# Four warm-up matmuls of ones instead of ten ahead of the first projection of a decoder layer on eight cores

## The chip, the cores and the metric

One Trainium2 chip, eight NeuronCores in two dies (cores 0 to 3 and 4 to 7). All eight cores run the same program, each on its own 128 of the 1024 tokens, and they exchange nothing while it runs. The metric is the device time of the slowest core in microseconds. Profiles come from one execution; each core's span runs from its first to its last instruction.

## The reference, cut to what matters

```python
h    = rms_norm(x, attn_norm_w)                     # x: 1 x 1024 x 1024, float32
proj = einsum('bsd,de->bse', h, w_in)               # 1024 -> 2304 columns
q, k, v, bg, cg, u = split(proj)                    # 8x64, 2x64, 2x64, 512, 512, 512
attn = sliding_window_attention(rms_norm(q), rms_norm(k), v, sinks)   # window 128
conv = bg * causal_dwconv3(cg * u, conv_mix_w)
mix  = concat([rms_norm(attn), rms_norm(conv)])
x    = x + einsum('bse,ed->bsd', mix, w_out)        # 1024 -> 1024
up   = causal_dwconv3(einsum('bsd,df->bsf', rms_norm(x), w_up), ffn_conv_w)   # 1024 -> 5632
g, uu = split(up)
x    = x + einsum('bsf,fd->bsd', silu(g) * uu, w_down)                # 2816 -> 1024
```

All matrices are float32 and are read once by every core.

## The kernel before, in words

Every core keeps the features on the partitions and the tokens on the free axis. It takes 257 tokens (its own 128 and those that the window and the two convolutions look back to) for keys and values, and 130 to 132 tokens for everything else. The work is a hand-written order of instructions for each engine, tied together by semaphores; there is no planner.

The start is this. SyncE's queue issues the loads in a fixed order (L310 to L329): first `x_k_v_first` (517 KB), then three `x_k_v` loads (513 KB each), then the single tiles of `w_in`, the constants and the ring of weight chunks. Each of the four head loads carries one pair of 128-row slices of x and the matching key and value weights. When a pair has landed, VectorE multiplies its two x slices by the norm's gain (`xg`, L763), ScalarE squares them (L390), and TensorE runs `project_kv(i)` (L547): four matmuls of 128x257, two for the keys and two for the values, which add into two PSUM banks over the four pairs. The profile counts each float32 matmul twice, so one pair is 8 records and the stage is 32 records.

Ahead of that stage TensorE runs a loop of matmuls of the tile `ones` by itself (L575). VectorE sets `ones` at the very start (L752). Their results go to the bank `proj_bank(2)` and nobody reads them: the first query projection starts that bank anew. They depend on nothing but the memset.

After the stage TensorE goes through the query projection (L527, with the matmul L582 that sums the squares of x in it), the attention, the gated convolution, the output projection, and then the 44 tiles of `w_up` (again L527) with the matching pieces of `w_down` (L720). All of these run in one fixed order on TensorE, and each waits for its operands by semaphores alone.

Of the kernel before, what the change touches and what calls it, by code (L numbers as in the profile page):

```python
# [86 lines left out]
def build(nc):  # L87
# [8 lines left out]
    with ExitStack() as ctx:  # L96
# [110 lines left out]
        def proj_bank(n):  # L207

            return SC[3] if n == 3 else bank[n if n < 3 else (n - 1) % 3]
# [305 lines left out]
        def _(pe):  # L515
# [55 lines left out]


            pe.wait_ge(ones_set, 1)
            for _ in range(10):
                pe.matmul(proj_bank(2)[:, 0:P], ones[:, :], ones[:, :], start=True, stop=True)  # L575
            for i in range(PAIRS):
                project_kv(i)
# [173 lines left out]
        def _(dve):  # L751
# [179 lines left out]
            def down_rest(f):  # L931

                src, _, _ = loaded(("down", f - f % 2))
                dve.wait_ge(wd_hi_out, f + 1)
                dve.tensor_tensor(wd_lo[:, f % RING, :], src[:, (f % 2) * D:(f % 2 + 1) * D],  # L935
                                  wd_hi[:, f % RING, :].bitcast(F32), ALU.subtract).then_inc(wd_lo_out, 1)
# [111 lines left out]
```

## Time and profile before

| | |
|---|---|
| median of the runs | 207.81 us (207.73 to 207.9, 2 runs) |
| the profiled execution | 207.91 us |
| its span on the slowest core (core 3) | 206.0 us |
| span of the other cores | 205.2 us (core 2), 179.7 to 182.3 us (the other six) |
| mean granted TensorE clock | 0.85 on cores 2 and 3, 0.99 to 1.00 on the others |
| TensorE busy on core 3 | 200.3 us of 206.0 us |

The granted clock is a share of 2.4 GHz. The profile's column for it reads 1.00 up to the first change that was recorded, so at the very start it has to be read together with the pace of the matmuls. A matmul's own duration is longer than the distance between the starts of two neighbours, as they overlap; a count in a stretch of time takes in those that began shortly before it.

### The profile page before, as it was taken

Reading aid. Unit: us, or ns where it says so; the run is one execution under the profiler, and the core shown is the slowest. Engines: PE = TensorE matmul, PEld = TensorE weight load, DVE = VectorE, ACT = ScalarE, POOL = GpSimd, SP = SyncE. Lnnn points to the kernel's source line nnn. Section 1 sums busy time; section 2 is a strip of 40 time slices with the busy share of each in tenths; the row PEclk is TensorE's granted clock in tenths of the full one; section 3 lists DMA queues with packets and bytes.
Section 4 is the critical chain, followed back from the end, with each engine's and each line's share of the span. In section 5 each row is a group of like instructions: output and inputs, shape, how many; then the busy total and the mean of one; then the engine's idle time right before and its main releaser. Section 6 shows DMA issues by size and latency. Waiting matters only on the chain.

```text
span 206.0 us, 3524 instructions; the slowest of 8 cores (179.7 to 206.0 us)
## 1 busy us (share of the span) xinstructions
PE 200.3 (97%) x1361; PEld 189.3 (92%) x1361; DVE 124.1 (60%) x361; ACT 62.7 (30%) x142; POOL 9.6 (5%) x30
## 2 busy tenths in 40 slices
PE   7799999999999999999999999999999999999993
PEld 7589997998899999999999999999999999999992
DVE  0453138683152211999777677666776776888862
ACT  2314341823311224633322332123323321333220
POOL 1000000000300461000000000000000000000000
PEclk9988888888888888888888888888888888999999
DMA  5999999999755299989897849597695959600002
GB/s 152 261 306 325 351 334 348 339 333 331 258 207 204 49 345 293 296 237 344 277 350 269 298 161 366 193 313 301 210 326 202 318 193 375 216 0 0 0 3 102
DMA packets 8223, 50.38 MB, mean 245 GB/s; under 512 B 912, under 2 KB 1296, under 8 KB 2832
## 3 DMA queue, kind: packets, MB, share of 16 engines
q1 hardware_dynamic: 8064, 49.91, 72.1%
q10 hardware_dynamic: 144, 0.26, 0.3%
q8 instruction: 11, 0.18, 0.3%
q14 instruction: 4, 0.03, 0.1%
HBM read 49.64 MB, written 0.52 MB: 244 GB/s over the span
## 4 chain that ended last, share of the span: by engine, by line
PE 94%; DMA 4%; DVE 0%; SPq 0%; DVEq 0%; issue 0%
PE bank L527 69%; PE bank L720 16%; DMA head<-x_k_v 4%; PE bank L547 3%; PE bank L626 1%; PE bank L568 1%; PE bank L557 1%; PE bank L733 0%; PE bank L633 0%; PE bank L608 0%; PE bank L582 0%; DVE prob L954 0%; PE bank L592 0%; SPq L310 0%; PE bank L663 0%; DVE xg L763 0%
## 5 line engine op out<-in xcount | busy, mean ns | idle before, releaser
L527 PEld LDWEIGHTS bank<-xg,ring 128*128 128x128 f32 x960 | 129.3, 216 | 2.8 <-issue 1.0
L527 PE MATMUL bank<-xg,ring 128*128 128x130 f32 (+1 forms) x960 | 130.8, 302 | 0.0
L935 DVE TENSOR_TENSOR wd_lo<-ring,wd_hi 128x1024 fp32r<-128x1024 f32 x22 | 26.8, 1220 | 4.0 <-ACT wd_hi L493 3.9
L923 DVE TENSOR_TENSOR z<-bank,r_f 128x130 f32<-128x130 f32 x44 | 12.9, 292 | 18.9 <-PE bank L527 18.7
L493 ACT ACTIVATE wd_hi<-ring 128x1024 fp32r<-128x1024 f32 x22 | 22.9, 1044 | 0.0
L720 PE MATMUL bank<-wd_hi,act_hi 128*128 128x512 f32 x44 | 20.4, 464 | 0.0
L506 ACT ACTIVATE act_hi<-gated 128x128 fp32r<-128x128 f32 x22 | 6.8, 310 | 43.7 <-DVE gated L944 43.7
L504 ACT ACTIVATE silu_g<-acc_g 128x128 f32<-128x128 f32 x22 | 6.8, 310 | 39.3 <-DVE acc_g L928 39.3
L720 PE MATMUL bank<-wd_lo,act_hi 128*128 128x512 f32 x44 | 18.5, 419 | 0.0
L720 PE MATMUL bank<-wd_hi,act_lo 128*128 128x512 f32 x44 | 18.4, 419 | 0.0
L527 PE MATMUL bank<-mix,ring 128*128 128x130 f32 x128 | 17.4, 308 | 0.0
L527 PEld LDWEIGHTS bank<-mix,ring 128*128 128x128 f32 x128 | 17.2, 223 | 0.0
L928 DVE SCALAR_TENSOR_TENSOR acc_u<-z,coef_sb,acc_u 128x128 f32<-128x128 f32 x44 | 15.5, 352 | 1.6
L928 DVE SCALAR_TENSOR_TENSOR acc_g<-z,coef_sb,acc_g 128x128 f32<-128x128 f32 x44 | 15.5, 352 | 1.6
L720 PEld LDWEIGHTS bank<-wd_hi,act_lo 128*128 128x128 f32 x44 | 9.2, 208 | 1.9
L720 PEld LDWEIGHTS bank<-wd_hi,act_hi 128*128 128x128 f32 x44 | 9.2, 210 | 1.0
L720 PEld LDWEIGHTS bank<-wd_lo,act_hi 128*128 128x128 f32 x44 | 9.2, 209 | 1.0
L547 PE MATMUL bank<-xg,head 128*128 128x257 f32 x32 | 8.0, 408 | 1.4 <-DVE xg L763 1.4
L547 PEld LDWEIGHTS bank<-xg,head 128*128 128x128 f32 x32 | 6.3, 202 | 3.0 <-DMA head<-x_k_v 1.1
L915 DVE TENSOR_TENSOR x<-bank,head 128x130 f32<-128x130 f32 x8 | 2.4, 294 | 9.9 <-PE bank L527 9.9
L944 DVE TENSOR_TENSOR gated<-silu_g,acc_u 128x128 f32<-128x128 f32 x22 | 6.4, 292 | 2.3
L763 DVE TENSOR_SCALAR xg<-head 128x257 f32<-128x257 f32 x8 | 2.5, 352 | 7.5 <-DMA head<-x_k_v_first 4.8
(127 smaller groups left out, 123.4 us busy)
## 6 DMA issues: line engine op xcount, KB each, us to landing
ring<-weights SPq DMA_DIRECT2D x42, 1024.0 KB, 8.3
ring<-single_tiles SPq DMA_DIRECT2D x6, 512.0 KB, 12.5
head<-x_k_v SPq DMA_DIRECT2D x3, 513.0 KB, 8.2
head<-x_k_v_first SPq DMA_DIRECT2D x1, 517.0 KB, 5.1
const_sb<-const SPq DMA_DIRECT2D x1, 256.5 KB, 12.1
out_rows<-prob ACTq DMA_DIRECT2D x1, 256.0 KB, 2.4
out_rows<-prob SPq DMA_DIRECT2D x2, 128.0 KB, 1.9
coef_sb<-coef SPq DMA_DIRECT2D x1, 86.0 KB, 11.0
```

Source lines behind the costliest of these rows:

```text
L493: act.activation(wd_hi[:, f % RING, :], src[:, (f % 2) * D:(f % 2 + 1) * D], ACT.Copy).then_inc(wd_hi_out, 1)
L504: act.activation(silu_g[:, f % 2, :], acc_g[:, f % 2, :], ACT.Silu).then_inc(silu_out, 1)
L506: act.activation(act_hi[:, f % RING, :], gated[:, f % 2, :], ACT.Copy).then_inc(act_hi_out, 1)
L527: mm = pe.matmul(out, w[:, (t * KT + k) * P:(t * KT + k + 1) * P], rhs(k), start=k == 0, stop=k == KT - 1)
L547: mm = pe.matmul(proj_bank(tile)[:, 0:KW], kv_weights(tile, k), xg[:, k, :], start=k == 0, stop=k == KT - 1)
L720: mm = pe.matmul(DOWN[n][:, :], a[:, r, :], w[:, r, cols], start=f == 0 and i == 0, stop=f == NF - 1 and i == 2)
L763: dve.tensor_scalar(xg[:, k, :], x_slice(k), head[:, k:k + 1], None, ALU.mult).then_inc(x_gained, 1)
L915: dve.tensor_tensor(x1[:, m, :], bank[OUT_BANK[m]][:, 0:FW], x_slice(m)[:, F0:KW], ALU.add).then_inc(x1_out, 1)
L923: dve.tensor_tensor(zt, UP[n % len(UP)][:, 0:FW], r_f[:, :], ALU.mult).then_inc(z_out, 1)
L928: dve.scalar_tensor_tensor(acc, zt[:, i:i + OWN], taps[i], acc, ALU.mult, ALU.add).then_inc(ff_chain, 1)
L935: dve.tensor_tensor(wd_lo[:, f % RING, :], src[:, (f % 2) * D:(f % 2 + 1) * D], wd_hi[:, f % RING, :].bitcast(F32), ALU.subtract).then_inc ...
L944: dve.tensor_tensor(gated[:, f % 2, :], silu_g[:, f % 2, :], acc_u[:, f % 2, :], ALU.mult).then_inc(gated_out, 1)
```

## The change

The loop that multiplies `ones` by `ones` runs four times instead of ten. Each pass is two records on TensorE, so 20 records become 8. The order and the number of all other instructions, on TensorE and on the other engines and queues, stay as they are.

```diff
             pe.wait_ge(ones_set, 1)
-            for _ in range(10):
+            for _ in range(4):
                 pe.matmul(proj_bank(2)[:, 0:P], ones[:, :], ones[:, :], start=True, stop=True)
             for i in range(PAIRS):
                 project_kv(i)
```

## Rows read from the trace of the kernel before

**Rows 1.** Cores: span and mean granted clock of each.

```profile
core 0: 182.0 us, clock 0.997
core 1: 179.7 us, clock 1.000
core 2: 205.2 us, clock 0.849
core 3: 206.0 us, clock 0.852
core 4: 181.3 us, clock 1.000
...
core 7: 182.3 us, clock 0.989
```

**Rows 2.** The page: the chain that ended last, shares of core 3's span.

```profile
PE 94%; DMA 4%; DVE 0%; SPq 0%; DVEq 0%; issue 0%
```

**Rows 3.** Timeline of TensorE, core 3: start us, us, what, count, [idle before].

```profile
1.06 4.61 PE L575 MATMUL bank<-ones 128*128 128x128 f32 x20 [1.06 <-DVE ones L752]
6.35 1.97 PE L547 MATMUL bank<-xg,head 128*128 128x257 f32 x8 [0.68 <-DVE xg L763]
9.06 6.06 PE L547 MATMUL bank<-xg,head 128*128 128x257 f32 x24 [0.73 <-DVE xg L763]
14.95 0.71 PE L527 MATMUL bank<-xg,ring 128*128 128x130 f32 x4
```

**Rows 4.** Stretches of TensorE, core 3: length, busy (count), granted clock, DMA share, GB/s.

```profile
9.06:11.50 2.44, 2.44 (x11) 1.00 0.99 301
11.52:14.95 3.43, 3.43 (x15) 0.81 0.95 315
14.95:173.70 158.75, 158.75 (x1098) 0.81 0.83 281
173.75:202.80 29.05, 29.02 (x213) 1.00 0.17 58
```

**Rows 5.** Timeline of VectorE, core 3: the gain for the four pairs.

```profile
5.85 0.62 DVE L763 TENSOR_SCALAR xg<-head 128x257 f32<-128x257 f32 x2 [4.84 <-DMA head<-x_k_v_first]
8.55 0.62 DVE L763 TENSOR_SCALAR xg<-head 128x257 f32<-128x257 f32 x2 [2.09 <-DMA head<-x_k_v]
...
11.78 0.62 DVE L763 TENSOR_SCALAR xg<-head 128x257 f32<-128x257 f32 x2 [0.57 <-DMA head<-x_k_v]
```

**Rows 6.** Stretches of TensorE, core 7.

```profile
1.06:4.20 3.14, 3.14 (x14) 1.00 0.59 161
4.21:5.10 0.89, 0.89 (x7) 1.00 0.90 176
5.20:7.15 1.95, 0.00 (x0) 1.00 0.91 221
7.18:7.78 0.60, 0.60 (x3) 1.00 1.27 376
7.78:11.20 3.42, 3.42 (x10) 0.50 0.97 270
```

**Rows 7.** Stretches of line 547 on core 0.

```profile
5.97:6.88 0.91, 0.91 (x2) 1.00 0.64 203
6.90:8.20 1.30, 1.30 (x7) 1.00 0.99 281
```

**Rows 8.** Stretches of TensorE, core 2.

```profile
6.10:11.70 5.60, 5.54 (x26) 1.00 0.99 306
11.72:173.90 162.18, 162.18 (x1116) 0.81 0.84 284
173.96:201.50 27.54, 27.54 (x203) 1.00 0.11 36
```

**Rows 9.** Timelines at the start of core 1: VectorE's first gain, TensorE's first pair.

```profile
4.58 0.62 DVE L763 TENSOR_SCALAR xg<-head 128x257 f32<-128x257 f32 x2 [3.57 <-DMA head<-x_k_v_first]
5.49 3.64 PE L547 MATMUL bank<-xg,head 128*128 128x257 f32 x16
```

## The prediction

> **What bounds the kernel now.** I read the view of the cores first. The time is that of the slowest core, and cores 2 and 3 stand apart: 205.2 and 206.0 us at a mean granted clock of 0.85, against 179.7 to 182.3 us at 0.99 to 1.00 on the other six [rows 1]. So what happens on cores 2 and 3 is the time. The chain of waits of core 3 is 94% TensorE [rows 2], and the stretches of TensorE show where the clock goes: 1.00 until 11.5 us, 0.81 from there to 173.7 us, 1.00 again to the end [rows 4]; core 2 has the same picture, 0.81 from 11.7 to 173.9 us [rows 8]. In both late stretches of core 3 TensorE is busy without a gap worth a name (158.75 of 158.75 us, 29.02 of 29.05 us [rows 4]). That is the main fact for the sum: once the first query projection has begun at 14.95 us [rows 3], work that TensorE is behind by is never made up, and reaches the end in full.
>
> Then I read the start. The 20 records of ones run from 1.06 to 5.67 us [rows 3]; the first pair of x slices is ready only when VectorE's gain has run at 5.85 us [rows 5], and TensorE begins the key and value stage at 6.35 us [rows 3]. The ones therefore cost core 3 nothing: TensorE waits 0.68 us for data after them. What they do to the clock is seen in their pace, as the clock column reads 1.00 ahead of its first record. On core 7, 14 ones fill 3.14 us (0.22 us each) up to 4.20 us, and the next 7 fill 0.89 us (0.13 us each) [rows 6]: TensorE begins at the lower level (1.2 GHz) and comes to the upper one (2.4 GHz) while it works. On core 0 that comes later: two records of line 547 fill 0.91 us up to 6.88 us, then seven fill 1.30 us [rows 7].
>
> Core 7 also shows what a pause does. Its data came late, so after the ones TensorE sat idle (busy 0.00 in 5.20 to 7.15 us); it began the stage at 1.00, and from 7.78 us the clock was 0.50 for 3.42 us although TensorE was then busy throughout [rows 6].
>
> **The change, part by part.** Removed: 12 of 20 records of ones, at 4.61 / 20 = 0.23 us each [rows 3], 2.8 us of TensorE time. Taken by itself this is worth nothing on core 3, since the records lie ahead of a wait for data that ends at 6.35 us either way. On core 1 the gain was running at 4.58 us and TensorE came to the stage only at 5.49 us [rows 9], so there up to 0.4 us of an earlier start is to be had (4.58 plus half of the pair's 0.62 us, and a hop); that is the bound below zero.
>
> Added: a pause. Eight ones end at about 1.06 + 8 x 0.23 = 2.9 us, and TensorE then stands for 6.35 - 2.9 = 3.4 us, longer than core 7's 2 us. The ones that are left end before the earliest rise that a core shows (4.2 us [rows 6]), so I take the key and value stage to begin at the lower level and the rise to come inside it. How long will TensorE work at the lower level? The nearest rows give both ends: on core 7 it worked from 1.06 to 4.2 us before the rise, 3.1 us; on core 0 from 1.06 to 6.88 us, 5.8 us with a short wait in it [rows 6, 7]. Core 7's later stretch at 0.50 lasted 3.42 us, between them. I take the middle, 4.5 us.
>
> Pace of one record of line 547: at the upper level 2.44 / 11 = 0.222 us (TensorE had been idle ahead of it, so none is carried in); at 0.81 it is 3.43 us for 15 less two that began earlier, 0.264 us [rows 4]; at 0.50, 3.42 us for 10 less two, 0.43 us [rows 6].
>
> Core 3, from 6.35 us: 4.5 us at 0.43 is 10.5 records, to 10.85 us. The other 21.5 at 0.222 take 4.8 us, to 15.6 us. The waits for the later pairs vanish, as the slower TensorE is behind them: the gain of the last pair is done at 12.4 us [rows 5]. Before, the stage ended at 14.95 us. What this comes to depends on the fall to 0.81, which no row explains, so I work it three ways. Before, it came 11.5 - 6.35 = 5.15 us after full pace in the stage.
>
> (a) It follows full pace at that distance (16.0 us) and ends when it did. By 16.0 us the kernel before had done (16.0 - 14.95) x 0.81 = 0.85 us of full-clock work past the stage, the changed one 0.4. It is 0.45 us behind: **+0.5 us**.
> (b) It comes at 16.0 us and lasts as long as before, thus ends 4.5 us later: another 4.5 x 0.19 = 0.85 us: **+1.3 us**.
> (c) It keeps its times, 11.5 to 173.7 us. Then 2.9 records fit between 10.85 and 11.5 us, the last 18.6 take 0.264 us each, and the stage ends at 16.4 us, 1.45 us late at 0.81: **+1.2 us**.
>
> The mean of the three is +1.0 us. With the short stretch of 3.1 us the stage ends where it did, at 14.95 us, and the three give +0.1 to +0.65; with 5.8 us it ends at 16.25 us (17.0 in the third way) and they give +0.9 to +1.95. So the bounds are -0.4 (the earlier start alone) and +1.95. The profiled execution took 207.91 us, 1.9 us around its span and 0.1 over the median; on the median the sum is 207.81 + 1.0 = **208.8 us**. Nothing else moves: the loads are issued by SyncE, which waits for none of these records, and VectorE's and ScalarE's first work waits for the loads alone. Later steps on them (the reading of the banks) come as much later as TensorE.
>
> **Rivals.** The smallest difference that a measurement of this kernel can tell from none is about 2%, 4.2 us.
>
> *Cover* (the slow start is hidden): the head loads set the pace of the stage anyway, as its waits show (0.68 and 0.73 us on core 3 [rows 3]), or the rise comes at once. Then 207.3 to 207.9 us. For it: the waits. Against it: from 9.06 us on, core 3's stage ran without a wait, 24 records.
>
> *Long low stretch*: 5.8 us or more at the lower level on core 2 or 3, with a fall that does not shift in our favour: +1.6 to +2.5, 209.4 to 210.3 us. For it: core 0, whose rise came so late.
>
> *No fall to 0.81* (faster): the fall comes only after dense work at the upper level on cores 2 and 3, 5.15 us of the stage on core 3, and on core 2 a stretch of 5.60 us that is busy for 5.54 [rows 3, 4, 8]. If the later and scattered rises keep the cores from whatever brings it about, every core runs as the other six do: 182.3 us (core 7 [rows 1]) + 1.9 + up to 1.0, so 185 us. Against it: after the stage 190 us of equally dense work follow, in which the cause has every chance to act.
>
> *The fall lasts to the end* (slower): before, 1.00 came back at 173.75 us although TensorE had no pause then. If that return is missed, 29.05 us [rows 4] become 29.05 / 0.81 = 35.9, +6.8 us, and with +1.0 the time is 215.6 us. It decides once 13.6 us of the 29 are lost: (4.2 - 1.0) / (1 / 0.81 - 1). Against it: cores 2 and 3 both have the return, at nearly the same time. The Trainium skill, in "TensorE: Matmul & The Clock Gate", section "Part 1: The HAM clock gate", has such a case: a peak-current limiter that takes a whole die to 13/16 of the clock when a third core of it runs dense matmuls, and holds it while the load lasts. The level of 0.81 agrees with that; the extent does not, as cores 0 and 1 of the same die kept 1.00 [rows 1], and neither does the end, as the load on cores 2 and 3 outlasted it. By that rule the time would be this rival's, 215.6 us.
>
> **How the numbers follow.** Forecast (208.0 to 209.4 us) 0.45; cover 0.17; long low stretch 0.20; no fall 0.13; fall to the end 0.05. The first three lie side by side and hold 0.82, so the range is 207.3 to 210.3 us, and leaves out 0.18. All three lie within 2% of the time before: same 0.82. Faster is the fourth case, 0.13; slower the fifth, 0.05.
>
> **What would show it.** In the profile of the changed kernel: 8 records of ones, ending near 2.9 us; an idle stretch of 2 to 4 us ahead of line 547; the first records of line 547 at 0.43 us instead of 0.22; the first of line 527 on core 3 up to 1.5 us later than 14.95; a fall to 0.81 that has moved by some microseconds or has not, with its end, which tells (a), (b) and (c) apart; everything behind it unchanged in pace. The prediction is wrong if line 547 runs at 0.22 us from its first record, or if any core's stretch at 0.81 is missing or reaches to the end.

## The result and the profile after

The changed kernel took 185.75 us at the median (184.09 to 208.05, 12 executions), the kernel before, beside it, 207.72 us (207.06 to 208.55, 10 executions). The ratio is 0.8896, 95% interval 0.8855 to 0.8937: faster, and far outside the range of 207.3 to 210.3 us. The ratio sets the changed kernel's executions with the full clock on all cores beside the ten of before, whose times are those of executions with a pair of cores at 0.81 for most of their length.

By the core clocks, 5 of the changed kernel's 13 listed executions had such a pair as well: cores 2 and 3, 4 and 5, or 6 and 7. Their median is 207.60 us, against 207.72 us before. The other 8 took 184.1 to 186.2 us, with a median of 184.77 us. So what moved is not the time at either clock but how often the low one came.

The profiled execution (185.33 us) is one of those without it. The view of the cores, which answers to [rows 1]:

```profile
core 2: 181.6 us, clock 0.998
core 3: 181.3 us, clock 0.998
core 4: 183.3 us, clock 1.000
core 5: 180.2 us, clock 0.998
```

Cores 2 and 3 now have the spans of the others. The start of TensorE on core 4, the slowest now, as a timeline (start us, us, what, count, [idle before]) to be held against [rows 3]:

```profile
1.06 2.07 PE L575 MATMUL bank<-ones 128*128 128x128 f32 x8 [1.06 <-DVE ones L752]
6.84 10.15 PE L547 MATMUL bank<-xg,head 128*128 128x257 f32 x32 [3.71 <-DVE xg L763]
16.83 0.61 PE L527 MATMUL bank<-xg,ring 128*128 128x130 f32 x4
```

Eight records of ones, 3.7 us of pause, then the stage in one piece without its inner waits: the slower TensorE is behind its data. Its pace stands in the stretches of TensorE (length, busy, count, granted clock, DMA share, GB/s), core 4 first, then core 0:

```profile
6.85:12.85 6.00, 6.00 (x14) 1.00 0.98 304
12.87:16.80 3.93, 3.93 (x19) 1.00 0.98 284
```

```profile
6.34:9.12 2.78, 2.78 (x7) 1.00 0.96 288
9.14:15.00 5.86, 5.82 (x27) 1.00 0.97 300
```

On core 4 the first 6.0 us hold 14 records, the next 3.9 us hold 19: the lower level, then the upper, though the column again reads 1.00 ahead of its first record. On core 0 the low part is 2.8 us long. The chain of waits names the same bound as before [rows 2]:

```profile
PE 94%; DMA 3%; DVE 0%; DVEq 0%; issue 0%
```

### The profile page after: what moved, and what is told of

The parts are those of the page before. It is cut to its first block, busy times and chain, and to the rows that moved or that the text cites. A ratio compares the mean times of both kernels' runs of the same rounds, so it can differ in the third digit from the quotient of the medians.

```text
span 183.3 us, 3500 instructions; the slowest of 8 cores (180.2 to 183.3 us)
## 1 busy us (share of the span) xinstructions
PE 175.3 (96%) x1349; PEld 164.5 (90%) x1349; DVE 123.0 (67%) x361; ACT 62.5 (34%) x142; POOL 9.5 (5%) x30
## 4 chain that ended last, share of the span: by engine, by line
PE 94%; DMA 3%; DVE 0%; DVEq 0%; issue 0%
PE bank L527 67%; PE bank L720 17%; PE bank L547 6%; DMA head<-x_k_v_first 3%; PE bank L568 1%; PE bank L626 1%; PE bank L557 1%; PE bank L733 0%; PE bank L633 0%; PE bank L608 0%; PE bank L582 0%; DVE prob L954 0%; PE bank L670 0%; DVE xg L763 0%; PE bank L655 0%; PE bank L663 0%
## 5 line engine op out<-in xcount | busy, mean ns | idle before, releaser
L527 PEld LDWEIGHTS bank<-xg,ring 128*128 128x128 f32 x960 | 111.4, 191 | 2.5 <-issue 0.8
L527 PE MATMUL bank<-xg,ring 128*128 128x130 f32 (+1 forms) x960 | 112.9, 275 | 0.0
L720 PE MATMUL bank<-wd_hi,act_hi 128*128 128x512 f32 x44 | 19.2, 435 | 0.0
L720 PE MATMUL bank<-wd_hi,act_lo 128*128 128x512 f32 x44 | 17.3, 393 | 0.0
L720 PE MATMUL bank<-wd_lo,act_hi 128*128 128x512 f32 x44 | 17.2, 391 | 0.0
L527 PE MATMUL bank<-mix,ring 128*128 128x130 f32 x128 | 14.7, 275 | 0.0
L527 PEld LDWEIGHTS bank<-mix,ring 128*128 128x128 f32 x128 | 14.5, 191 | 0.0
L547 PE MATMUL bank<-xg,head 128*128 128x257 f32 x32 | 10.1, 492 | 3.7 <-DVE xg L763 3.7
L547 PEld LDWEIGHTS bank<-xg,head 128*128 128x128 f32 x32 | 8.1, 256 | 5.7 <-DMA head<-x_k_v_first 4.0
L720 PEld LDWEIGHTS bank<-wd_hi,act_lo 128*128 128x128 f32 x44 | 8.3, 188 | 2.0
```

What stands on the lines that cost most here:

```text
L527: mm = pe.matmul(out, w[:, (t * KT + k) * P:(t * KT + k + 1) * P], rhs(k), start=k == 0, stop=k == KT - 1)
L547: mm = pe.matmul(proj_bank(tile)[:, 0:KW], kv_weights(tile, k), xg[:, k, :], start=k == 0, stop=k == KT - 1)
L720: mm = pe.matmul(DOWN[n][:, :], a[:, r, :], w[:, r, cols], start=f == 0 and i == 0, stop=f == NF - 1 and i == 2)
```

## The experiments

Two theories stood after the result. **A**: whether a pair of cores falls to 0.81 depends on the chip and the moment alone; the change does nothing to it and costs a little at the start. **B**: the fall comes more often where the key and value stage begins at the upper level, so the cold start of the change keeps it away. (In the first expectations theory 1 is B, theory 3 is A, and theory 2 gives the ones' own load the blame. "6 of 13" in the first of them should read 5 of 13.) The eighteen runs below were made on four chips; the first two groups shared one, and each later group had its own. Which chip the executions of the result ran on is not on record.

### First group: the number of ones, and ones that are zeros

```diff
-            for _ in range(10):
+            for _ in range(0):        # e1; 7 in e2, 16 in e3
```

> No ones at all; TensorE's first work is the key and value stage. Theory 1 (what brings the fall to 0.81 on two cores is that the clock has already risen when the stage begins; where the stage itself starts at the lower level the fall comes in only a part of the executions): as with four ones, some executions without any 0.81 at 184 to 186 us, some with it at 207 to 208 us. Theory 2 (the number of ones, as load of their own, sets how often the fall comes): still fewer executions with 0.81 than the 6 of 13 of the changed kernel, 0 to 3 in 10. Theory 3 (the number of ones has no part in it, chance): nearly all executions with 0.81, as in the kernel before, or any share.

> Seven ones, ending near 4.4 us: some cores then rise during the ones, others inside the stage. Theory 1: a share of executions with 0.81 between those of four and of ten ones, 5 to 9 in 10, and 207.6 us where it comes. Theory 2: the same by the count alone, 7 to 8 in 10. Theory 3: any share, no order between four, seven and ten.

> Sixteen ones, ending at 6 to 8 us; every core's clock has risen by the end of them and the stage begins at the upper level, up to 2 us later than with ten. Theory 1 and 2: every execution with 0.81 on two cores, 207.5 to 209.5 us. Theory 3: as any kernel, no reason for all.

```diff
-            pe.wait_ge(ones_set, 1)
+            pe.wait_ge(ones_set, 2)
             for _ in range(10):
-                pe.matmul(proj_bank(2)[:, 0:P], ones[:, :], ones[:, :], start=True, stop=True)
+                pe.matmul(proj_bank(2)[:, 0:P], k_sq[:, 0:P], k_sq[:, 0:P], start=True, stop=True)
...
+            dve.memset(k_sq[:, 0:P], 0.0).then_inc(ones_set, 1)
             dve.memset(ones[:, :], 1.0).then_inc(ones_set, 1)
```

> Ten matmuls of a tile of zeros by itself in place of ten of ones: the same instructions and the same rise of the clock, without current for switching data. Theory 1 (the early rise decides): as the kernel before, every execution with 0.81, 207.7 us. Theory 2 (the ones' own load decides): as the changed kernel or better, 185 us in at least half of the executions.

Measured, with the kernel before on the same chip at 184.2 us without 0.81:

| kernel | without 0.81: ratio to before (95%) | executions with 0.81 |
|---|---|---|
| no ones (e1) | 1.0057 (1.0032 to 1.0082), 185.2 us | 0 of 12 |
| seven (e2) | 1.0030 (1.0005 to 1.0056), 185.1 us | 0 of 12 |
| ten, the kernel before | | 2 of 35 |
| sixteen (e3) | 0.9998 (0.9967 to 1.0029), 184.0 us | 2 of 12 |
| ten of zeros (e4) | 0.9998 (0.9971 to 1.0025), 184.2 us | 4 of 12 |

The kernel before, at 207.7 us in every execution until then, is a 184.2 us kernel here in 33 of 35. That alone takes most of the measured 11% away from the change. Theory 1 missed its shares as well: it had 5 to 9 in 10 with seven ones, and every execution with sixteen and with zeros. Theory 2 falls as far as it lays the blame on the operands: zeros, with the instructions and the early rise of ten ones, had the 0.81 most often. It is a narrow test, as a tile of ones is as constant as a tile of zeros, and it says nothing of the number of matmuls. With seven ones five of the eight traced cores began the stage at the lower level. The table's first column is a price list of the cold start: nothing saved by more ones, +0.6 us with seven, +1.0 us with none.

### Second group: the two kernels side by side, and a pause with a warm stage

The kernel before unchanged (e5), the change unchanged (e6), and the change with more ones behind the pause (e7):

```diff
             for _ in range(4):
                 pe.matmul(proj_bank(2)[:, 0:P], ones[:, :], ones[:, :], start=True, stop=True)
+            pe.wait_ge(x_gained, 1)
+            for _ in range(16):
+                pe.matmul(proj_bank(2)[:, 0:P], ones[:, :], ones[:, :], start=True, stop=True)
```

> The kernel before, unchanged, so that its trace and its share of 0.81 stand beside the others on one chip. In the first four experiments it had 0.81 on two cores in 2 of 35 executions, in the runs of the prediction in 10 of 10. Theory A (the ones set the start's clock and the start alone; the 0.81 comes and goes with the chip and the hour, whatever the number of ones): 184.2 us without 0.81, about 207.7 with it, a share like that of the other kernels of this call. Theory B (a stage that begins at the upper level brings the 0.81 more often): a larger share than with four ones, the same as with the split ones.

> The changed kernel again, on the same chip as the kernel before. Theory A: without 0.81 it is 0.5 to 1.0 us longer than the kernel before (no ones were 1.0 us longer, seven 0.6), 184.7 to 185.2 us, and it shows 0.81 as often as the others here. Theory B: the same time without 0.81, and 0.81 in fewer executions than the kernel before, none or one where that has several.

> Four ones as in the change, then a wait for the first x slice, then 16 more records-pairs of ones before the stage: the long pause stays, but the stage begins after 3.5 us or more of ones, with the clock up on most cores. Theory A: the stage starts 3.5 us later and runs at the upper level, 185.5 to 187 us, with 0.81 as often as the others here. Theory B: the same time, and 0.81 as often as the kernel before, not as with four ones.

Four ones: 184.8 us, ratio 1.0025 (0.9998 to 1.0051), no 0.81 in 12. The kernel before: 184.3 us, 0.81 in 5 of 23, and as e5 in 1 of 12. The split kernel: 187.9 us, ratio 1.0193 (1.0144 to 1.0243), longer than the 185.5 to 187 us expected, with 0.81 in 1 of 6. Its stage on core 7 is warm and dense, and late; the timeline:

```profile
6.37 6.08 PE L578 MATMUL bank<-ones 128*128 128x128 f32 x32 [3.23 <-DVE xg L766]
12.29 7.12 PE L547 MATMUL bank<-xg,head 128*128 128x257 f32 x32
19.24 0.61 PE L527 MATMUL bank<-xg,ring 128*128 128x130 f32 x4
```

(This is the later run of the kernel, e17.) Warming up once the data is there costs more than working cold: 32 records of ones take 6 us, while the stage itself at the lower level would have lost at most about 3 (14 records at 0.43 instead of 0.22 us on core 4 of the result).

The ten ones do not always do their task either. In e5, core 6 began its stage at the lower level, as the stretches show (9 records in 3.6 us, then 25 in 5.1 us):

```profile
6.69:10.30 3.61, 3.61 (x9) 1.00 0.96 289
10.32:15.40 5.08, 5.08 (x25) 1.00 0.98 286
```

### Third group: a chip on which every execution has 0.81

```diff
-            for _ in range(10):
+            for _ in range(2):        # e9; 4 in e8 (the change), 13 in e10
```

> The changed kernel once more, for the count of executions in which two cores are granted 0.81. So far on this chip: kernels whose stage begins at the lower level on most cores (0, 4 and 7 ones) 0 of 36, the others (10 and 16 ones, zeros, the split ones) 15 of 100. Theory A (one share for all kernels): about 11 in 100, 1 or 2 in 12. Theory B (the stage's beginning at the upper level brings it): 0 or 1 in 12, and about 15 in 100 in the kernel before.

> Two ones, for the same count with another number of ones on the side of the lower level. Theory A: 1 or 2 in 12. Theory B: 0 or 1 in 12. Without 0.81: 184.8 to 185.2 us, as with none and with four.

> Thirteen ones, ending near 5 to 6.5 us, on the side of the upper level. Theory A: 1 or 2 in 12. Theory B: 1 to 4 in 12. Without 0.81: 184.0 to 184.3 us, as with ten and with sixteen.

> The four and sixteen ones with the pause between, for the count: the pause is there and the stage begins at the upper level. 1 of 6 so far. Theory A: 1 or 2 in 12. Theory B: 1 to 4 in 12; were it the pause and not the level that keeps the 0.81 away, none. Without 0.81: 187.8 us as before.

The expectations were written for the chip of the first two groups; the runs came on another. On this chip all four kernels and the kernel before ran with cores 4 to 7 at a mean clock of 0.83 to 0.84 in every execution but one of the split kernel, where all eight cores were at 0.84 to 0.85; in many of them a pair of cores 0 to 3 was at 0.92 to 0.94 besides. Medians: four ones 212.08 us (8 executions), two 212.42, thirteen 211.61, split 216.09 (11), the kernel before 211.91 (11). No count separates the theories here; a cold start does not keep the 0.81 away on this chip. But the traces show the fall with either start. Stretches of core 4, first with four ones (e8), then with thirteen (e10):

```profile
6.13:11.37 5.24, 5.24 (x12) 1.00 0.97 297
11.39:15.19 3.80, 3.80 (x19) 1.00 0.99 312
15.21:51.08 35.87, 35.87 (x258) 0.81 0.99 337
51.10:60.15 9.05, 9.05 (x84) 1.00 0.65 224
60.17:204.67 144.50, 144.50 (x966) 0.81 0.67 222
```

```profile
6.08:11.03 4.95, 4.95 (x25) 1.00 0.98 291
11.05:49.73 38.68, 38.68 (x272) 0.81 0.99 327
49.75:57.62 7.87, 7.87 (x73) 1.00 0.98 341
57.64:204.39 146.75, 146.75 (x977) 0.81 0.65 217
```

With four ones the stage is cold to 11.4 us and the fall comes at 15.2 us; with thirteen the stage is warm and the fall comes at 11.0 us. So the fall moves with the rise, here by 4.2 us; on cores 2 to 7 of the two traces it came 2.8 to 4.6 us later with the cold start. The last return does not move with it: 204.7 against 204.4 us. That is like the first of the prediction's three ways, but not the picture that it was worked out for: the low clock is interrupted here for 8 to 9 us near 50 us, and the last return comes as TensorE runs out of work (busy for 2.21 of the 4.30 us behind it in e8), while in the kernel before 29 us of dense work followed it [rows 4]. What sets that return stays open.

The same chip shows what the 0.81 is made of. Core 0 with four ones:

```profile
19.70:34.76 15.06, 15.06 (x108) 0.81 1.00 343
34.78:76.65 41.87, 41.87 (x376) 1.00 0.93 310
76.67:91.73 15.06, 15.06 (x104) 0.81 0.98 330
```

and core 0 with thirteen ones:

```profile
5.00:77.09 72.09, 71.89 (x604) 1.00 0.99 326
77.11:92.18 15.07, 15.07 (x98) 0.81 1.00 343
```

Separate stretches of about the same 15 us, with TensorE busy throughout; one of them begins near 77 us in both kernels, inside the first `w_up` tiles. On cores 0 and 1 the early stretch is there with the cold start and absent with the warm one, the opposite of what theory B would have; cores 2 and 3 had an early stretch with either start (at 18.4 us on core 2 with four ones, at 14.3 us with thirteen). This is one execution of each.

### Fourth group: counts on a chip between the two

The kernels of e6, e1, e3 and e4 again, unchanged.

> Four ones, lower level at the stage's start. Theory A (the chip alone sets the share of executions with 0.81): the same share as the kernel before in this call. Theory B (the level at the stage's start has a part in it): clearly fewer than the kernel before, where that has some but not all. If all executions on this chip have 0.81: B has no part there, and the time is 0 to 0.5 us above the kernel before.

> No ones, lower level at the stage's start, on one chip with the kernel before. Theory A: the kernel before's share. Theory B: as with four ones, clearly fewer. Without 0.81: 1.0 us above the kernel before; with it in all executions: 0.3 to 1.0 us above.

> Sixteen ones, upper level at the stage's start. Theory A and B alike: the kernel before's share; B adds that it is above that of four and no ones. Time: within 0.3 us of the kernel before, at either clock.

> Ten matmuls of zeros, upper level at the stage's start as in the kernel before. Theory A and B alike: the kernel before's share; B adds that it is above that of four and no ones. Were the ones' own load the cause, this would be on the side of four and none. Time: within 0.3 us of the kernel before, at either clock.

0.81 in 1 of 12 with four ones, 0 of 12 with none, 4 of 12 with sixteen, 4 of 13 with zeros, 4 of 35 in the kernel before. Without it: four ones 1.0033 (1.0001 to 1.0064), none 1.0055 (1.0029 to 1.0081), sixteen 0.9991 (0.9948 to 1.0034), zeros 1.0003 (0.9970 to 1.0035). The directions are those of theory B, but 1 of 12 and 0 of 12 against 4 of 35 is not the clear difference that it asked for.

### Fifth group: the pause or the level

The sparse kernel (e16) has small products all the way to the stage (the edit against the kernel before):

```diff
-            pe.wait_ge(ones_set, 1)
-            for _ in range(10):
-                pe.matmul(proj_bank(2)[:, 0:P], ones[:, :], ones[:, :], start=True, stop=True)
+            for n in range(13):
+                pe.wait_ge(ones_set, n + 2)
+                pe.matmul(proj_bank(2)[:, 0:32], ones[:, :], ones[:, 0:32], start=True, stop=True)
...
+            for n in range(13):
+                if n:
+                    dve.wait_ge(ones_set, n + 1)
+                dve.memset(k_sq[:, 0:2 * P], 0.0).then_inc(ones_set, 1)
```

> In place of the ten ones, thirteen small products (32 columns) spread over the time until the first x slice comes, each behind a memset of VectorE: no long pause ahead of the stage, but little work on TensorE. If the clock stays at the lower level until the stage, as I expect: 184.8 to 185.3 us without 0.81. Level theory: 0.81 in 0 or 1 of 12 executions where the kernel before has it in part. Pause theory: as often as the kernel before.

> Four ones, the pause, sixteen ones, then the stage at the upper level: 187.8 us without 0.81. Level theory: 0.81 as often as the kernel before or more often, 1 to 4 of 12. Pause theory: 0 or 1 of 12.

> The changed kernel beside the two, for the count on the same chip. Both theories: 0 or 1 of 12 with 0.81 where the kernel before has it in part, and 184.8 us without.

The sparse kernel took 185.31 us, ratio 1.0051 (1.0034 to 1.0069), 0.81 in 0 of 12. Part of its longer time may be the edit's own: the memsets hold up VectorE's first gain until 5.90 us, and the stage begins at 6.90 us on all eight cores, where with ten ones in e5 it began at 5.0 to 7.1 us. Its stage on core 4 began at the lower level, as meant:

```profile
1.34:6.85 5.51, 5.51 (x26) 1.00 0.84 230
6.91:12.46 5.55, 5.55 (x14) 1.00 0.95 305
12.48:16.60 4.12, 4.12 (x20) 1.00 0.97 278
```

The split kernel took 188.18 us, with 0.81 in 0 of 5; four ones 184.8 us without, ratio 1.0020 (0.9996 to 1.0045), and 0.81 in 1 of 12; the kernel before had it in 3 of 23. The sparse kernel, which has no long pause, points to the level, but with 3 of 23 beside it 0 of 12 is weak; the split one, 1 of 11 over both groups, decides nothing.

### The counts together

| on the three chips that show 0.81 in part | executions with it |
|---|---|
| stage begins at the lower level on most cores: none, four, seven ones, sparse | 2 of 84 |
| ten ones (the kernel before and e5) | 15 of 128 |
| sixteen ones | 6 of 24 |
| ten of zeros | 8 of 25 |
| split | 1 of 11 |

If one share held for both, 2 or fewer of the 17 on the side of 84 would come once in some 90 times (all ways of sharing them out, counted); the first executions, 5 of 13 against 10 of 10, once in some 380. Theory A alone fits this badly. Theory B fits three of the four chips, in direction and in order, and not the fourth. What it is about the warm start that brings the fall is open. No kernel here has many full-size ones and a cold start, so the level at the stage's beginning and the mere number of ones ahead of it are not told apart; and no execution of the changed kernel with its fall was traced on a chip where it is rare.

No kernel here beats both. At the full clock, ten to sixteen ones are the fastest; where the fall is to be feared but not certain, four ones lose half a microsecond and had 0.81 in 2 of 36 instead of 15 of 128.

## Why the prediction was wrong

**The step that failed** is that the working carried the fall to 0.81 over into the changed kernel. The three cases that need it were given 0.82; the rival "no fall to 0.81" had a chance of 0.13, and it was the outcome: 184.1 to 186.2 us in the executions without the fall, 185 us as worked out there. The working took the 0.81 of cores 2 and 3 for a property of the kernel, since the one trace and both times had it. It is a property of the execution and the chip as well: the same kernel before ran without it in 33 of 35 executions, then in 18 of 23, 31 of 35 and 20 of 23, and on one chip never. Two agreeing times and one trace could not tell the two apart.

The rival's number came out, its condition only in part. It had the later rises keep every core from the fall; 5 of 13 executions fell all the same, and the kernel before reaches 184.2 us with its early rise. The counts say that the cold start makes the fall rarer, not why. The reason given against the rival, that 190 us of equally dense work give the cause every chance, failed as well: the executions without 0.81 did the same work, and no core in them had a mean clock below 0.988. Only on the chip that always has the fall did a trace show one that came late (core 0 of e10, at 77.1 us).

**The likeliest case** needed a pair at 0.81. Where both kernels had it, its size can be tested: forecast +1.0 us on the median; measured 207.60 against 207.72 us in the first executions, and 212.08 against 211.91 us on the chip that always has it. So -0.1 and +0.2 us: the sign is not settled, and the size was too large. On that chip the fall moved and the last return did not, as in the first of the three ways, whose +0.5 us was the nearest; taking the mean of the three put the forecast too high.

**The removed ones**: worth nothing by themselves, as said; TensorE waits 3.7 us for data on core 4 in their place.

**The cold stage**: right. It began at the lower level on all eight cores, on core 4 at 14 records in 6.0 us (0.43 us had been read off core 7 [rows 6]); the low part lasted from 2.8 us on core 0 to 6.0 us on core 4, 4.5 us in the mean of the eight, where the middle taken was 4.5 us between 3.1 and 5.8. The waits for the later pairs vanished on seven cores; core 6 still waited 0.38 us for the last one. So the rival "cover" did not hold, as the cost below shows, and core 4's low part was as long as the rival "long low stretch" asked, on a core without the fall.

**What it costs at the end**: without 0.81, +0.4 to +0.6 us in three comparisons (1.0025, 1.0033, 1.0020), half of the +1.0 us. With no ones it was +1.0 us. The step that work which TensorE is behind by is never made up held between the slowest cores, but not for all cores. Between the slowest cores of the result's trace and of e5 the first query projection is 1.34 us apart (16.83 us on core 4, 15.49 us on core 6) and the span 1.4 us (183.3 and 181.9 us); but these two executions lie 1.46 us apart, more than the medians do. In the means of the eight cores of e5 and e6, one execution of each on one chip, the first query projection begins 0.82 us later with four ones (15.05 against 14.23 us) and the span is 0.5 us longer (181.5 against 181.0 us). A core that is early gives some of its lead back: core 2 of e5, the first at its query projection, waits 0.56 us for a chunk of the ring at 26.66 us. What sets the half between the medians is not settled by these traces.

**The rival "the fall lasts to the end"** did not come in the changed kernel's first executions. The rule of the Trainium skill beside it ("TensorE: Matmul & The Clock Gate", "Part 1: The HAM clock gate") takes a whole die to 13/16 of the clock when a third core of it runs dense matmuls, and holds it while the load lasts. The level is met, at 0.81. The extent mostly is not: of the 32 executions with 0.81 on the three chips, 24 had it on a single pair of cores and 7 on both pairs of one die. The duration is not: core 0 of e8 had two stretches of 15.06 us at 0.81, with 41.87 us at the full clock and TensorE just as busy between them.

## What to carry to other kernels

When the slowest core of a profile runs at another clock than its neighbours, ask first whether that clock belongs to the kernel: give the case without it a chance like the case with it, since a few agreeing times from one chip cannot tell. Compare two kernels only at the same clock; here the change that measured 11% faster is 0.2 to 0.3% slower at equal clock. Warm-up work pays only while TensorE would stand idle anyway: more ones after the data had landed cost 3.6 us against the kernel before.

## What was not expected of the hardware

- The 0.81 came to pairs of cores (0 and 1, 2 and 3, 4 and 5, 6 and 7), mostly to one pair alone (24 of 32 executions on the three chips that show it in part). Where both pairs of a die had it their mean clocks could differ (0.969 and 0.970 on cores 0 and 1, 0.939 and 0.941 on cores 2 and 3 in e8); in one execution they were alike (0.82 on cores 0 to 3 in e15).
- On the chip that always has it, it came in stretches of about 15 us on cores 0 to 3, one of them near 77 us with either start; on cores 4 to 7 it held for some 145 us on end.
- Chips differ: every execution on one, 2 to 5 of 23 to 35 on three others, for the same kernel.
- Zeros as operands of the warm-up did not keep the fall away: ten products of zeros had it in 8 of 25 executions. Operands that vary were not tried.
